# Weight loads queued behind the first six small loads, and the bias table moved into the value projections

## The edit

The weights are queued later and part of the preparation is moved behind the projections:

- ScalarE issues only the constants and the first five vectors (six loads) at the start, on `rows_loaded`. SyncE waits for these six before it issues the w_in pieces, and TensorE's first transposes wait for the same six. They fill half 0 of `vrow`; the other nine vectors fill half 1 and now have `later_loaded`. `x` is issued at the start as before.
- The nine vectors, the three arrays of the bias table, the four lambda vectors and the router weights are issued by ScalarE after its last copy of `run_h`.
- The sum of squares of tile 1 is taken by VectorE in one `tensor_tensor_reduce` (its product goes into `h` and is overwritten), and tile 1 of `h` is scaled by ScalarE; tile 0 the other way round. So each engine squares one tile and scales one.
- `run_b` and the transpose of half 1 (`run_v2`) stand on TensorE behind the first depth step of the value projections, in banks 4 and 5, and VectorE's parts of both behind its copies of `run_p`. The table's store, the window load and the ada_w loads follow from there on SyncE's queue in the old order.

The core of the diff:

```diff
@@ -304,9 +304,11 @@
                 w = 512 // self.per
                 return ps[:, self.banks[i // self.per], w * (i % self.per):w * (i % self.per) + w]
 
-            def pe(self, pe, free=None):
+            def pe(self, pe, free=None, beside=None):
                 depth = len(self.jobs[0].mms)
                 for k in range(depth):
+                    if beside is not None:
+                        beside(k)
                     for i, j in enumerate(self.jobs):
                         if k == 0 and free is not None:
                             free(pe, i)
@@ -793,6 +795,7 @@
 
 
         rows_loaded = sem("rows_loaded")
+        later_loaded = sem("later_rows_loaded")
         table_loaded = sem("bias_parts_loaded")
         lam_loaded = sem("lambda_loaded")
         x_loaded = [sem(f"x{t}_loaded") for t in range(NT)]
@@ -817,8 +820,8 @@
         plog = sb("plog", [512], early)
         lamv = probsT[:, 0, 0:4 * HD].rearrange("p (a d) -> p a d", a=4)
         junk = view(probs, 1, D)[:, 0, :]
-        a1 = Steps(sem("p1_act"), rms_names(NT) + ["silu", "lam"])
-        v1 = Steps(sem("p1_dve"), ["zeros", "cols", "var", "h0", "h1", "lamsum", "scp"])
+        a1 = Steps(sem("p1_act"), ["sq0", "sd", "h1", "silu", "lam"])
+        v1 = Steps(sem("p1_dve"), ["zeros", "var", "inv", "h0", "cols", "lamsum", "scp"])
         t1 = sem("p1_table_stored")
         win_loaded = sem("window_loaded")
 
@@ -828,11 +831,9 @@
         tjobs = [Job([((12, 0, REL), rel_b[0:32, :], hot[0:32, 0:REL], True, True, False, None)],
                      lambda bank: nc.vector.tensor_tensor(plog[0:12, 0:REL], bank[0:12, 0:REL], plog[0:12, 0:REL], ALU.add),
                      "dve")]
-        run_v = Run(cjobs)
+        run_v = Run(cjobs[0:1])
         run_h = Run(transposes(KC, lambda t, c: h[:, t, c * P:(c + 1) * P], lambda c: hT[:, c, :],
                                scale=lambda c: vc(V_N1 + c)))
-
-        run_b = Run(tjobs, (4,))
 
         def projections():
             jobs = []
@@ -856,31 +857,41 @@
             return jobs
 
         run_p = Pass(projections(), (0, 1, 2, 3, 4, 5, 6, 7), 2)
+        run_b = Run(tjobs, (4,))
+        run_v2 = Run(cjobs[1:2], (5,))
         run_pv = Pass(value_jobs(), (0, 1, 2, 3), 1, w_in_used)
 
         x_dram = A["x"].rearrange("b (t p) d -> p (b t) d", p=P)
         @block.tensor
         def _(pe):
-            pe.wait_ge(rows_loaded, 16 * 15)
+            pe.wait_ge(rows_loaded, 16 * 6)
             run_v.pe(pe)
             run_v.finished(pe)
-            pe.wait_ge(v1.sem, v1.at("h1"))
+            pe.wait_ge(v1.sem, v1.at("h0"))
+            pe.wait_ge(a1.sem, a1.at("h1"))
             run_h.pe(pe)
-            pe.wait_ge(table_loaded, 16 * 3)
-            run_b.pe(pe)
             run_h.finished(pe)
-            run_b.finished(pe)
             run_p.pe(pe)
 
             def free(pe, i):
                 run_p.out_of(pe, 2 * i)
                 run_p.out_of(pe, 2 * i + 1)
-            run_pv.pe(pe, free)
+
+            def beside(k):
+                if k == 1:
+                    for n in (8, 9, 10, 11):
+                        run_p.out_of(pe, n)
+                    pe.wait_ge(table_loaded, 16 * 3)
+                    run_b.pe(pe)
+                    pe.wait_ge(later_loaded, 16 * 9)
+                    run_v2.pe(pe)
+            run_pv.pe(pe, free, beside)
 
         @block.sync
         def _(sp):
             for t in range(NT):
                 sp.dma_start(x[:, t, :], x_dram[:, t, :]).then_inc(x_loaded[t], 16)
+            sp.wait_ge(rows_loaded, 16 * 6)
             feed(sp, SLOTS)
             sp.dma_start(cx[:, :, :], A["ctx_2"].rearrange("b (t p) d -> p (b t) d", p=P)).then_inc(cx_loaded, 16)
 
@@ -900,27 +911,29 @@
                     ("c_ctx_2", V_C + 8, 8), ("subln_g", V_SUB, 1), ("mla_q_norm_2", V_QN, 4),
                     ("mla_kv_norm_2", V_KVN, 2), ("na_b_qkv_2", V_BQKV, 24), ("ln1_g_2", V_LN, 16),
                     ("ln1_b_2", V_LN + 16, 16), ("ln2_g_2", V_LN + 32, 16), ("ln2_b_2", V_LN + 48, 16), ("norm_f_g", V_NF, 8)]
-            for name, at, n in rows:
-                a = A[name]
-                a = a.rearrange("(n f) -> n f", f=P) if len(a.shape) == 1 else a.rearrange("l (n f) -> (l n) f", f=P)
-                load(vrow[at % P:at % P + n, at // P, :], a)
+
+            def load_rows(some, landed):
+                for name, at, n in some:
+                    a = A[name]
+                    a = a.rearrange("(n f) -> n f", f=P) if len(a.shape) == 1 else a.rearrange("l (n f) -> (l n) f", f=P)
+                    load(vrow[at % P:at % P + n, at // P, :], a, landed)
+            load_rows(rows[0:5], rows_loaded)
+            act.wait_ge(v1.sem, v1.at("zeros"))
+            nc.scalar.activation(small[:, 62:63], zeros[:, 0:1], ACT.Sqrt)
+            act.wait_ge(x_loaded[0], 16)
+            nc.scalar.activation(junk, x[:, 0, :], ACT.Square, accum_out=small[:, 0:1]).then_inc(a1.sem, a1("sq0"))
+            act.wait_ge(v1.sem, v1.at("var"))
+            nc.scalar.activation(small[:, 0:NT], small[:, 0:NT], ACT.Sqrt).then_inc(a1.sem, a1("sd"))
+            act.wait_ge(v1.sem, v1.at("inv"))
+            nc.scalar.activation(h[:, 1, :], x[:, 1, :], ACT.Identity, scale=small[:, 1:2]).then_inc(a1.sem, a1("h1"))
+            run_h.ev(act, "act")
             load(hot[0:32, :], A["bucket_hot"], table_loaded)
             load(plog[0:12, :], A["pattern_log"], table_loaded)
             load(rel_b[0:32, :], A["rel_bias"], table_loaded)
-            act.wait_ge(v1.sem, v1.at("zeros"))
-            nc.scalar.activation(small[:, 62:63], zeros[:, 0:1], ACT.Sqrt)
-            for t in range(NT):
-                act.wait_ge(x_loaded[t], 16)
-                if t:
-                    act.wait_ge(a1.sem, a1.at(f"sq{t - 1}"))
-                nc.scalar.activation(junk, x[:, t, :], ACT.Square, accum_out=small[:, t:t + 1])\
-                  .then_inc(a1.sem, a1(f"sq{t}"))
-            act.wait_ge(v1.sem, v1.at("var"))
-            nc.scalar.activation(small[:, 0:NT], small[:, 0:NT], ACT.Sqrt).then_inc(a1.sem, a1("sd"))
+            load_rows(rows[5:], later_loaded)
             for i, name in enumerate(("lam_q1", "lam_k1", "lam_q2", "lam_k2")):
                 load(lamv[:, i, :], A[name].partition_broadcast(P), lam_loaded)
             act.dma_start(w_r[:, :, :], A["w_router"].rearrange("l (k p) e -> p (l k) e", p=P)).then_inc(wr_loaded, 16)
-            run_h.ev(act, "act")
...
@@ -934,14 +947,19 @@
             nc.vector.memset(zeros[:, :], 0.0).then_inc(v1.sem, v1("zeros"))
             nc.vector.memset(scp[:, :, :], 0.0)
             run_v.ev(dve, "dve")
+            dve.wait_ge(x_loaded[1], 16)
+            link(dve, nc.vector.tensor_tensor_reduce(h[:, 1, :], x[:, 1, :], x[:, 1, :], 1.0, 0.0, ALU.mult, ALU.add,
+                                                     small[:, 1:2]))
+            dve.wait_ge(a1.sem, a1.at("sq0"))
+            nc.vector.tensor_scalar(small[:, 0:NT], small[:, 0:NT], 1.0 / D, 1e-6, ALU.mult, ALU.add)\
+              .then_inc(v1.sem, v1("var"))
+            dve.wait_ge(a1.sem, a1.at("sd"))
+            nc.vector.reciprocal(small[:, 0:NT], small[:, 0:NT]).then_inc(v1.sem, v1("inv"))
+            dve.wait_ge(v1.sem, v1.at("inv"))
+            nc.vector.tensor_scalar(h[:, 0, :], x[:, 0, :], small[:, 0:1], None, ALU.mult).then_inc(v1.sem, v1("h0"))
             run_v.finished(dve)
             nc.vector.memset(small[:, 61:62], 0.0).then_inc(v1.sem, v1("cols"))
-            rms_dve(dve, a1, v1, [(NT, D, 1e-6)], 0)
-            for t in range(NT):
-                nc.vector.tensor_scalar(h[:, t, :], x[:, t, :], small[:, t:t + 1], None, ALU.mult)\
-                  .then_inc(v1.sem, v1(f"h{t}"))
             run_h.ev(dve, "dve")
-            run_b.ev(dve, "dve")
 
             dve.wait_ge(lam_loaded, 16 * 4)
             lam4 = lamv[:, :, :].rearrange("p (a b) d -> p a b d", a=2)
@@ -960,6 +978,8 @@
             link(dve, nc.vector.tensor_tensor(small[:, 24:25], small[:, 5:6], small[:, 4:5], ALU.subtract))
             link(dve, nc.vector.tensor_scalar(small[:, 25:26], small[:, 24:25], -0.2, None, ALU.add))
             run_p.ev(dve, "dve")
+            run_b.ev(dve, "dve")
+            run_v2.ev(dve, "dve")
             run_pv.ev(dve, "dve")
 
 
```

## The program it belongs to

```python
y   = rms_norm(x, norm1_g)                    # x: 256 x 1024
qkv = y @ w_in                                # w_in: 1024 x 3072, 12.6 MB
qa, ka, va, qd, kd, vd = split(qkv, 6)        # six parts of 512 columns
# four differential heads and eight dilated heads; every score gets a bias
# rel_bias[t5_bucket(k - q), head], the dilated heads also a pattern mask
s = (q * 64 ** -0.5) @ k.T + bias(k - q, head)
p = softmax(s)   # differential heads: softmax(s1) - lam * softmax(s2)
o = p @ v
```

## The kernel as it stood

| | us |
|---|---|
| median of 3 executions | 2659.75 |
| lowest and highest | 2657.06, 2670.86 |
| the profiled execution, its own time | 2659.27 |
| its span, first to last instruction | 2657.5 |
| TensorE busy in the span | 2200.3 (83%) |
| VectorE, ScalarE, GpSimd busy | 533.1, 244.6, 30.0 |
| share of the span on the chain that ended last: TensorE, DMA, VectorE | 58%, 33%, 5% |

### Its profile

The page is one execution under the profiler, slowest core; times in us unless marked ns, Lnnn a source line. Parts: engine busy times, 40 slices in busy tenths (PEclk is TensorE's granted clock), DMA queues, the critical chain, the costliest instruction groups (busy, mean ns, idle before and its releaser), DMA issues.

```text
span 2657.5 us, 27028 instructions
## 1 busy us (share of the span) xinstructions
PE 2200.3 (83%) x11636; PEld 1134.9 (43%) x11636; DVE 533.1 (20%) x931; ACT 244.6 (9%) x550; POOL 30.0 (1%) x60
## 2 busy tenths in 40 slices
PE   6996978977687788778778655579989999989998
PEld 5553433432233333333333111146556656445665
DVE  0134111223101101110110311123310021063002
ACT  1121200100000000000000000011110020061000
POOL 0000000000000000000000000000000020000000
PEclk9998989989899899999989889989999999999999
DMA  7671599998999999999999999974094431124450
GB/s 269 251 284 69 223 424 409 425 390 362 425 416 420 419 418 417 420 420 412 420 416 405 424 425 425 423 313 179 16 320 147 153 134 64 64 78 134 152 158 32
DMA packets 146333, 781.00 MB, mean 294 GB/s; under 512 B 11156, under 2 KB 66171, under 8 KB 93491
## 3 DMA queue, kind: packets, MB, share of 16 engines
q1 hardware_dynamic: 139880, 769.45, 72.4%
q10 hardware_dynamic: 6346, 9.95, 1.2%
HBM read 778.29 MB, written 1.07 MB: 293 GB/s over the span
## 4 chain that ended last, share of the span: by engine, by line
PE 58%; DMA 33%; DVE 5%; issue 2%; ACT 1%; ACTq 0%; POOL 0%; SPq 0%; POOLq 0%; DVEq 0%
PE ps L285 15%; DMA ring<-in_mlp_w 12%; DMA ring<-in_w_down 10%; PE ps L1958 8%; PE ps L1965 8%; DMA ring<-in_w_gate 7%; PE ps L1721 4%; PE ps L413 4%; PE ps L1590 3%; PE ps L316 3%; PE ps L1562 3%; PE ps L1567 2%; PE ps L1601 2%; PE ps L439 1%; DMA ring<-in_w_up 1%
## 5 line engine op out<-in xcount | busy, mean ns | idle before, releaser
L1562 PE MATMUL ps<-ring,xe 128*32 128x512 f32 x2048 | 297.5, 648 | 138.7 <-DMA ring<-in_w_up 54.2
L1590 PE MATMUL ps<-ring,expert_work 128*32 128x512 f32 x1408 | 226.0, 703 | 31.4 <-DMA ring<-in_w_down 20.1
L1567 PE MATMUL ps<-ring,xe 128*32 128x256 f32 x2048 | 202.8, 464 | 0.0
L1562 PEld LDWEIGHTS ps<-ring,xe 128*32 128x32 f32 x2048 | 57.4, 113 | 256.4 <-issue 90.9
L1567 PEld LDWEIGHTS ps<-ring,xe 128*32 128x32 f32 x2048 | 73.1, 112 | 171.3 <-issue 171.3
L1590 PEld LDWEIGHTS ps<-ring,expert_work 128*32 128x32 f32 x1408 | 60.7, 123 | 188.6 <-issue 126.3
L1576 PE MATMUL ps<-cst,expert_work 128*128 128x128 f32 x96 | 24.9, 430 | 138.5 <-DVE expert_work L1624 138.5
L1721 PE MATMUL ps<-ring,h 128*128 128x512 f32 x256 | 114.1, 598 | 14.3 <-DMA ring<-in_mlp_w 14.3
L1713 PE MATMUL ps<-hT,ring 128*128 128x256 f32 x512 | 114.8, 382 | 11.6 <-DMA ring<-in_mlp_w 11.6
L1958 PE MATMUL ps<-mlp_x_hT,ring 128*128 128x256 f32 x512 | 114.3, 383 | 1.9 <-DVE mlp_x_hT L364 1.9
L1958 PE MATMUL ps<-mlp_n_hT,ring 128*128 128x256 f32 x512 | 112.6, 379 | 1.8 <-DVE mlp_n_hT L364 1.8
(11 more groups left out here) (376 smaller groups left out, 2137.6 us busy)
## 6 DMA issues: line engine op xcount, KB each, us to landing
ring<-in_w_gate SPq DMA_DIRECT2D x128, 1408.0 KB, 18.8
ring<-in_w_up SPq DMA_DIRECT2D x128, 1408.0 KB, 19.2
ring<-in_w_down SPq DMA_DIRECT2D x112, 1536.0 KB, 23.7
ring<-in_mlp_w SPq DMA_DIRECT2D x96, 1024.0 KB, 9.0
ring<-in_ada_w SPq DMA_DIRECT2D x32, 1536.0 KB, 9.1
ring<-in_w_in SPq DMA_DIRECT2D x8, 1536.0 KB, 21.8
ring<-in_na_w_qkv SPq DMA_DIRECT2D x12, 1024.0 KB, 9.0
ring<-in_w_down SPq DMA_DIRECT2D x16, 512.0 KB, 23.9
```

Source lines behind the costliest of these rows:

```text
L1562: nc.tensor.matmul(ps[32 * j:32 * j + 32, up, :], xe[:, k, :], w[:, :, 4 * j:4 * j + 4], start=(k == 0), stop=(k == KC - 1))
L1567: last = nc.tensor.matmul(ps[32 * j:32 * j + 32, 2, 256 * up:256 * up + 256], xe[:, k, :], two, start=(k == 0 and not up), stop=(k == KC - ...
L1590: last = nc.tensor.matmul(ps[32 * j:32 * j + 32, 1 + half, :], hgT[:, at:at + 32], w[:, (c - c0) * D + 512 * half:(c - c0) * D + 512 * hal ...
```

## On the chip

New time over old: 0.9952, so close to no change.

The changed kernel took 2649.18 us (median of 7 executions, 2642.2 to 2653.64) against 2660.66 for the kernel before (7 executions, 2657.06 to 2670.86): ratio 0.9952 with a 95% interval of 0.9935 to 0.9969. It is faster, by about half a percent. Forecast were 2648.0 us and a range of 2645.0 to 2652.5; the medians lie 11.5 us apart, and 11.3 were forecast. The profiled execution took 2649.18 us, with a span of 2647.4.

The account below looks back on a forecast made before the run. The prediction took TensorE's late start, behind fifteen small loads slowed by the weights, as the bound. Gain 12.9 less 0.4 (clock) and 1.2 (table) gave 11.3 us: 2648.0 us, range 2645.0 to 2652.5.

Parts of the forecast that it names:

- The bound: Ahead of the experts TensorE's work moves the end; the change can shorten the 28.57 us before the first projection product.
- Part 1, R: Start of the kernel: the six small loads have landed at 7.5 us, when x's second tile lands.
- the two ends: Bounds on the six loads' landing: 5.6 us from the quickest landing, 11.1 from a 32 KB load among the weights.
- Part 2: From the six loads' landing to the first projection product: 3.9 then 4.3 us, start at 15.7, gain 12.9.
- Part 3, the weights: Ahead of the projections: the first w_in piece lands 6.3 us after issue, 1.8 before it is wanted; cost nothing.
- Part 4, the clock: First projection products: up to 1.5 us may run at half pace on TensorE's lower clock; cost 0.4 us (0 to 0.8).
- the sign that was named, slow first records: In the changed profile, the first few projection records of line 318 should be slower than 217 ns apart.
- Part 5: Value projections: the bias table's product and the second vrow transpose return on the path; cost 1.2 us.
- Part 6, the window: Before the attention: bias window lands at 88.1 us, attention starts at 101.1, 13 us of cover; cost nothing.
- The late-window rival: Before the attention: window lands at 126.1, attention starts 25.0 us late, total 2673.0 us; chance 0.04.
- Part 7: ScalarE's seventeen moved load issues, behind its last hT copy, run up to 22.5 us; no copy due before 65 us.
- Everything behind should keep its distances.: After the attention starts: later stretches, including the experts' long DMA stretch, shift earlier by the same 11 us.

Follow-up runs that it names:

- the two runs with all three: Changed kernel with statistics of x first and products of zeros at the start and behind the attention, with and without the weights' hold: ratios 0.9927 and 0.9901.

## Looking back

### Why the prediction was right, and where not

- **The bound.** Right: the start of the projections moved the end, and the DMA engines' idle stretch ahead of the experts let it through (the page's slices of DMA read 6871699989 now at their beginning, with the same single tenth in the fourth).
- **Part 1, R.** 8.2, not 7.5. x's second tile does land at 7.47; the step that stood in for the six, "when x's second tile lands", is 0.75 short. Of the two ends, 5.6 was far off, and 10.66 is where they land when the weights are not held, near the upper end of 11.1. The six report behind x, as the prediction had it from the Trainium skill (DMA: Bandwidth & Descriptors, Queues, rings and completion order); these runs agree with that but do not isolate it.
- **Part 2.** 3.91 from R to the first transpose (3.9), 4.27 from there to line 318 (4.3): right, the sum of squares at 1.22 and 0.08 included. That the statistics need not stand behind R was seen (0.7 charged) but its worth, 1.45, only by a run.
- **Part 3, the weights.** Landing 6.3 after issue, cover 1.9: right.
- **Part 4, the clock.** The mis-sized term: 0.4, with ends of 0 and 0.8. In the two profiles of the changed kernel it was 0; in two runs with the same start it was 2.0 and 2.4. In the first two the sign that was named, slow first records, did not show. Its upper end was taken from one execution of the kernel before (3.7 to 5.8 us from the first transpose to the rise), but the moment of the rise differs from execution to execution: in the run with the table at the eighth step it came near 20 us, 8 us behind the first transpose. Before the change, three profiles had no such loss, with 5.6 to 5.8 us from the first transpose to the first product. Those 1.5 us more are not enough of a reason: with the table back in its place the distance was 6.4, and the loss 1.4 in the projections and 0.6 in the table's product.
- **Part 5.** 1.19 for 1.2.
- **Part 6, the window.** Cover 14 for 13; the store's 1.5 us for 2.6. The attention came at 101.46 and 101.54 for 101.1. The late-window rival was priced at one microsecond for each behind the 101.1; the run that made it late showed that the pause also costs clock (9.27 us for 5.06).
- **Part 7.** The seventeen moved issues end at 22.3, for 22.5, and nothing on the chain waits for them.
- **"Everything behind should keep its distances."** The step that failed: the distance from attention to expert 0 is 174.4 or 177.5 us in the same kernel, and the experts' stretch behind it differs by up to 4 (1412.8 and 1416.8 in the two profiles of before). A shift of 11 us read from one profile of each kernel carries 3 us of the first, either way. That the end came out within 1.2 us of the forecast owes something to chance.
- **The chances.** The measured ratio, 0.9952, is on the inner side of the half percent, where 0.74 had been put.

What stays open: why the rise comes when it comes, and the rest of the differences between executions of one kernel (2642.2 to 2653.64), of which the first 300 us, as far as these profiles show, hold 5 to 6. Open too is how filled pauses shorten the experts' stretch, and what they add to this change. In the kernel before they gave a ratio of 0.9960; on top of the change the ratio hardly moved (0.9949 for 0.9952, with intervals of about 0.0015 to either side), though the profile is 5.2 us ahead at the last expert (1688.8 for 1694.0).

### What to carry to other kernels

Ask of every load at the start who waits for it first, and let the first instruction wait for those alone: that was worth four fifths of the earlier start of TensorE's first instruction here (8.9 of 11.3 us), and needs no holding back of the large loads. Where a stretch of a microsecond decides, look at what the engine did just before it: a pause of TensorE can cost its own length and then some of the work behind it. Filling TensorE's pauses with products of zeros was worth 0.4% in the kernel before, nearly as much as this change, and nothing that the totals can tell on top of it. And take two profiles of each kernel before one explains three microseconds.

### What was not expected of the hardware

The profile gives a granted clock of 1.00 from 12 to 20 us in every run without products of zeros at its start, while one and the same product takes 634 ns in some of them and 379 ns in others: there the durations tell the level, the column does not. With such products the column can show it (0.79 and 0.86 in the two runs with all three). The granted clock of the later stretches (0.65 at 200 us) does agree with the durations. A 24 KB store to device memory and the wait for it took 1.5 us with idle DMA engines and 13.2 behind the weights.
